# Value projections by token instead of by feature, and the value blocks of one layer put last

## The chip, the cores and the metric

One core of a Trainium2 chip runs the whole kernel in one launch. The metric is the device time of an execution in microseconds (us). The engines are named as in the profile: PE multiplies matrices, ACT is the scalar engine, DVE the vector engine, SP here only issues the loads of weights.

## What is computed

Two decoder blocks run over 256 tokens of 1024 features (the latents), a pooling and gating layer and then a layer with sparse attention and retention, each with a feed-forward part. Two further blocks follow that also carry 256 context tokens: one with differential attention, one with grouped attention, each between two half-weight feed-forward parts, all modulated by rows that one small projection makes from a condition (adaLN). The parts that matter here:

```python
z = h @ w_in                                    # the retention layer (odd_mixer)
q, kc, vc, ks, vs, kw, vw, gt, rq, rk, rv, rg = jnp.split(z, splits, axis=-1)
...
def project(t):                                 # differential layer, for latents and context
    q, k, v = jnp.split(t @ w_in, [...], axis=-1)
q, k, v = project(h)
qc, kc, vc = project(hc)
q, k = apply_rope_2(q, cos, sin), apply_rope_2(k, cos, sin)
...
sc = jnp.einsum('blhid,bkhid->bihlk', qb, kb) * scale
p = jax.nn.softmax(sc, axis=-1)
p = p[:, 0] - lam_full * p[:, 1]
o = jnp.einsum('bhlk,bkhd->blhd', p, vb)        # sums over the tokens k
...
m = jax.nn.silu(cond) @ w + b                   # adaLN, 72 blocks of weights
```

The last product sums over tokens, so as an operand on PE the values need the tokens on the partitions. The other projections are used with the features there.

## The kernel before

**Weights.** All weights come as blocks of 1 MB (128 x 2048 numbers) through a ring of four slots, RAW. `load_weights` (L202) has SP issue block n when block n-4 is done (`block_done`). A projection is made of three products of rounded operands: ACT writes the rounded weights (`splits`, L223), DVE the rest in two halves (L230, and L243 in `other_half`), and PE adds high by high, high by low and low by high. One block is 48 matmuls L264, the weights 128 x 128 stationary and 256 tokens moving, for two tiles of 128 features. `landed` holds PE until the halves are there. Modulation blocks need no splitting: `modulation` (L1103) does eight matmuls per block (L1115), and after each fourth copies a row (L1124, ACT), picks it apart on PE (L1129) and adds on DVE.

**Lanes.** The latents X, the context C and the modulation 'a' are three generators. There is no table of the order: X runs its sequence (`x_sequence`, L1223), and at each `yield` a pacing function (`pace` L1185, `fill` L1170) puts pieces of C and of 'a' between, by a clock that counts 2.9 per half block and 1.2 per modulation block. `need` and `want` run the other lanes until something is there; `hold_bank` (L1217) runs 'a' until its open row is complete and then stops it, since attention takes its bank. C copies a block's result out only when its next block begins (`after`). So a changed number of yields in one sequence moves the others' pieces too.

**Linears.** `linear` (L375) makes features on partitions: both tiles of a block go to one bank, ACT copies it (L412). A call with one block, as X often makes, always takes BANK[0], and so waits for the copy before. `by_token` (L762) then transposes values: four transposes of 128 x 128 to a bank (L769, PE) and a copy (L772, ACT).

**The retention layer.** Its 14 blocks come one by one, between them the two compressions: `hidden_of(kv, h)` (L1448, 16 matmuls with weights of their own, unsplit), after h=1 a copy (L1456, ACT), `finish` (L1461 on PE, a gelu L1463 on ACT), and `blocks_of` (L1436, DVE) for the next. The retention's values are blocks 9 and 10. After block 12 come 8 transposes, `hold_bank`, and the sparse attention in 16 units (L1571).

**The differential layer.** X takes its blocks in the order 4 to 11 (keys, values) and 0 to 3 (queries); keys and queries are turned by ropes, which need a swap of halves (`swap_halves`, L746 and L747, issued from ACT) and DVE (`turn_halves`, L758), one step before each block. Then the 16 value transposes and `attend` (first matmuls L935). C takes keys, values, queries, then its 16 transposes in four groups with a yield after each. In the last layer, C makes only keys and values, two blocks, which X asks for with `want` before its attention.

## Time and profile before

| | |
|---|---|
| median of 3 runs | 2716.85 us (2714.37 to 2720.96) |
| profiled execution, first to last instruction | 2725.8 us; a time around it is not given |
| PE busy | 2528.6 us, 93% |
| DVE busy | 1707.1 us, 63% |
| ACT busy | 1248.6 us, 46% |
| mean granted clock of PE | 0.966 |

Busy times overlap between engines. PE's matmuls are pipelined: a matmul's row gives 0.28 us, while the next starts 0.12 us after it; so what one costs is read from start to start. In brackets behind a row stands how long its engine sat idle before it, and what it waited for.

### The profile page before, as it was taken

What the parts mean: (1) busy time and instruction counts of PE and PEld (TensorE: products, weight loads), DVE (VectorE), ACT (ScalarE), POOL (GpSimd) and SP (SyncE); (2) the same over time, 40 slices, a digit from 0 to 9 for tenths busy, and PEclk for the clock granted to TensorE, in tenths of its full rate; (3) what the DMA queues carried; (4) which work ended last, traced back from release to release, by engine and by line L of the source; (5) the groups of instructions that cost most, each with busy time, mean ns of one, the idle gap of its engine ahead of it and who ended that gap; (6) DMA issues with size and microseconds to landing.
All of it is one profiled execution on the core that took longest, in us unless ns stands there. A gap on an engine that the chain in (4) does not pass through costs nothing.

```text
span 2725.8 us, 48854 instructions
## 1 busy us (share of the span) xinstructions
PE 2528.6 (93%) x20780; PEld 2395.9 (88%) x20780; DVE 1707.1 (63%) x2804; ACT 1248.6 (46%) x1697; POOL 1.2 (0%) x6
## 2 busy tenths in 40 slices
PE   6799997999999999999888998999999999887998
PEld 5689996888998999999887898999999999756997
DVE  6565574656766565566767576577655557646655
ACT  4443453444544444445445554455444345435443
POOL 0000000000000000000000000000000000000000
PEclk9899999999999999999898999999999999888999
DMA  6456656533555665544351344555545555363453
GB/s 218 181 200 242 241 203 229 189 109 124 186 202 216 236 226 196 211 147 154 132 174 52 120 171 154 185 175 173 179 170 179 180 177 183 114 215 137 170 178 116
DMA packets 71591, 480.14 MB, mean 176 GB/s; under 512 B 8784, under 2 KB 9296, under 8 KB 17744
## 3 DMA queue, kind: packets, MB, share of 16 engines
q1 hardware_dynamic: 66240, 468.74, 48.8%
q10 hardware_dynamic: 5136, 8.28, 1.0%
q8 instruction: 166, 2.72, 0.4%
q14 instruction: 49, 0.40, 0.0%
HBM read 471.48 MB, written 1.05 MB: 173 GB/s over the span
## 4 chain that ended last, share of the span: by engine, by line
PE 73%; DVE 13%; ACT 7%; DMA 4%; issue 3%; ACTq 0%; DVEq 0%
PE bank L264 64%; ACT whi L223 4%; DVE wlo L243 2%; DMA raw<-w_main 2%; DVE wlo L230 2%; PE bank L1115 2%; DMA raw<-w_down 1%; PE bank L997 1%; PE bank L935 1%; DVE ARX L686 1%; DVE HX L637 1%; DVE tmpx L631 1%; PE bank L985 1%; PE bank L553 0%; PE bank L1639 0%
## 5 line engine op out<-in xcount | busy, mean ns | idle before, releaser
L264 PE MATMUL bank<-HNX_hi,whi 128*128 128x256 f32 x2968 | 866.2, 293 | 64.3 <-DVE wlo L243 24.4
L223 ACT ACTIVATE whi<-raw 128x2048 fp32r<-128x2048 f32 (+1 forms) x378 | 705.5, 1868 | 334.6 <-PE bank L264 149.4
L264 PE MATMUL bank<-HNX_hi,wlo 128*128 128x256 f32 x2968 | 849.8, 287 | 0.0
L264 PE MATMUL bank<-HNX_lo,whi 128*128 128x256 f32 x2968 | 834.6, 286 | 0.0
L230 DVE TENSOR_TENSOR wlo<-raw,whi 128x1024 fp32r<-128x1024 f32 (+1 forms) x378 | 453.4, 1199 | 570.1 <-ACT whi L223 569.5
L264 PEld LDWEIGHTS bank<-HNX_hi,whi 128*128 128x128 f32 x2968 | 582.4, 196 | 91.7 <-issue 50.7
L264 PEld LDWEIGHTS bank<-HNX_hi,wlo 128*128 128x128 f32 x2968 | 583.1, 196 | 0.0
L264 PEld LDWEIGHTS bank<-HNX_lo,whi 128*128 128x128 f32 x2968 | 573.2, 196 | 1.1 <-issue 0.9
L243 DVE TENSOR_TENSOR wlo<-raw,whi 128x1024 fp32r<-128x1024 f32 (+1 forms) x378 | 450.8, 1193 | 0.0
L264 PE MATMUL bank<-HNC_hi,whi 128*128 128x256 f32 x1344 | 390.2, 290 | 11.6 <-DVE tmpc L448 4.5
L264 PE MATMUL bank<-HNC_lo,whi 128*128 128x256 f32 x1344 | 381.7, 284 | 0.0
L264 PE MATMUL bank<-HNC_hi,wlo 128*128 128x256 f32 x1344 | 381.6, 284 | 0.0
L264 PE MATMUL bank<-GX_hi,whi 128*128 128x256 f32 x1056 | 302.6, 287 | 4.0 <-DVE wlo L243 3.9
L264 PE MATMUL bank<-GX_lo,whi 128*128 128x256 f32 x1056 | 298.7, 283 | 0.0
L264 PE MATMUL bank<-GX_hi,wlo 128*128 128x256 f32 x1056 | 298.6, 283 | 0.0
L264 PEld LDWEIGHTS bank<-HNC_hi,whi 128*128 128x128 f32 x1344 | 259.2, 193 | 22.5 <-issue 7.9
L264 PEld LDWEIGHTS bank<-HNC_lo,whi 128*128 128x128 f32 x1344 | 259.4, 193 | 0.6 <-issue 0.2
L264 PEld LDWEIGHTS bank<-HNC_hi,wlo 128*128 128x128 f32 x1344 | 259.2, 193 | 0.0
L264 PEld LDWEIGHTS bank<-GX_hi,whi 128*128 128x128 f32 x1056 | 202.4, 192 | 10.4 <-DVE wlo L243 7.8
L264 PEld LDWEIGHTS bank<-GX_lo,whi 128*128 128x128 f32 x1056 | 202.5, 192 | 0.1
L264 PEld LDWEIGHTS bank<-GX_hi,wlo 128*128 128x128 f32 x1056 | 202.4, 192 | 0.0
L465 ACT ACTIVATE GX_hi<-tmpx 128x512 fp32r<-128x512 f32 x66 | 41.7, 632 | 250.0 <-DVE tmpx L461 250.0
(349 smaller groups left out, 2923.7 us busy)
## 6 DMA issues: line engine op xcount, KB each, us to landing
raw<-w_main SPq DMA_DIRECT2D x270, 1024.0 KB, 4.8
raw<-w_ada SPq DMA_DIRECT2D x72, 1024.0 KB, 4.8
raw<-w_down SPq DMA_DIRECT2D x72, 1024.0 KB, 4.9
raw<-w_down SPq DMA_DIRECT2D x36, 768.0 KB, 4.2
raw<-w_cmp SPq DMA_DIRECT2D x4, 1024.0 KB, 4.8
tmpx<-ARX ACTq DMA_DIRECT2D x18, 128.0 KB, 4.8
tmpx<-ARX ACTq DMA_DIRECT2D x32, 64.0 KB, 4.7
HX<-x_in SPq DMA_DIRECT2D x2, 512.0 KB, 6.0
```

The lines of the kernel that those rows point to most:

```text
L223: NS.activation(WHI[q % HIS][:, 0:size], RAW[m % SLOTS][:, 0:size], ACT.Copy).then_inc(sems["w_hi"], 1)
L230: NV.tensor_tensor(WLO[m % SLOTS][:, 0:half], RAW[m % SLOTS][:, 0:half], WHI[q % HIS][:, 0:half].bitcast(fp32), SUB)
L243: NV.tensor_tensor(WLO[m % SLOTS][:, half:size], RAW[m % SLOTS][:, half:size], WHI[q % HIS][:, half:size].bitcast(fp32), SUB).then_inc(sem ...
L264: return NT.matmul(dst, (WHI[ordinal[n] % HIS], WLO[n % SLOTS])[w][:, k * 2 * P + col:k * 2 * P + col + P], x[xp][:, kx, :], start=start, ...
L465: NS.activation(g[0], S.TMP[p % 2][:, :], ACT.Copy).then_inc(hi.sem, 1)
L631: NV.tensor_tensor(S.TMP[k % 2][:, 0:T], S.Y[:, k, :], S.wide_y[:, 0:T], MUL).then_inc(sc.sem, 1)
L637: NV.tensor_tensor(S.H[:, k, :], S.H[:, k, :], S.TMP[k % 2][:, 0:T], ADD).then_inc(re.sem, 1)
L686: NV.scalar_tensor_tensor(S.Y[:, k, :], S.H[:, k, :], gain(k), S.wide_h[:, 0:T], MUL, MUL).then_inc(no.sem, 1)
L935: mm = NT.matmul(bank[:, c0 + c * T:c0 + (c + 1) * T], q[pr, :], k[pr, :], start=True, stop=True)
L985: mm = NT.transpose(turn_bank[:, c * P:(c + 1) * P], PB[w % 3][:, 0, c * P:(c + 1) * P], ident)
L997: mm = NT.matmul(out_bank[:, 0:P], v, PT[b][:, c * P:(c + 1) * P], start=c == 0, stop=c == len(vs) - 1)
L1115: mm = NT.matmul(bank[32 * g:32 * g + 32, 0:T], CCOL[:, k, 6 - 2 * r:38 - 2 * r], RAW[n % SLOTS][:, k * T:(k + 1) * T], start=r == 0 and k ...
```

## The change

Three places make their values in another way: the retention's values (blocks 9 and 10), X's values and C's values of the differential layer (blocks 8 to 11 each). Now the normed tokens are the stationary operand (128 features x 128 tokens) and the weights move, 512 columns in one matmul; the result has tokens on partitions. A block holds 512 features of the output and half of the input, so two blocks add up in two banks, one for each half of the tokens. Each block is 24 matmuls (3 products, 4 parts of 128 input features, 2 halves of tokens). The two copies per pair of blocks go straight to where attention reads. All 40 transposes and the 10 copies L772 behind them go; the host arranges these weights differently. X's value blocks in the differential layer come last, after the queries, with the rope steps between as a hook; their first pair uses banks 2 and 3, the second 0 and 1. In the retention layer, both value blocks stand where block 9 stood, and nothing where block 10 stood; the retention's values and outputs swap memory.

```diff
+            def token_tiles(S, n, banks, ks, start, stop, signal=None):
+                landed(n)
+                for m in range(2):
+                    for j, (k, kx) in enumerate(ks):
+                        for w, xp in ((0, 0), (1, 0), (0, 1)) if pe else ():
+                            weights = (WHI[ordinal[n] % HIS], WLO[n % SLOTS])[w][:, k * W_TOK:(k + 1) * W_TOK]
+                            mm = NT.matmul(banks[m][:, :], S.HN[xp][:, kx, m * P:(m + 1) * P], weights, start=start and j == 0 and (w, xp) == (0, 0),
+                                           stop=stop and j == len(ks) - 1 and xp == 1)
+                    if pe and m == 0 and signal is not None:
+                        mm.then_inc(signal.sem, 1)
+                    if m == 0:
+                        splits(n, False, apart=True)
+                        opened[0] = S.tag
+                        yield ("d",)
+                    opened[0] = None
+                other_half()
+                if pe:
+                    mm.then_inc(sems["block_done"], 1)
+
+            def tokens(S, name, block, n_halves, dst, ready=(), hook=None):
+                marks = []
+                for h in range(n_halves):
+                    banks = S.pair if S.lag else (S.tiles[2 * (h % 2)], S.tiles[2 * (h % 2) + 1])
+                    tile = up(f"{S.tag}_tile")
+                    for c in range(2):
+                        if hook is not None:
+                            hook()
+                        yield ("D",)
+                        n = take(S.tag, "w_main", MAIN[name] + block + 2 * h + c)
+                        if c == 0:
+                            settle(S)
+                            on(pe, *ready, *(free.get(b.name) for b in banks))
+                        yield from token_tiles(S, n, banks, [(k, 4 * c + k) for k in range(4)], c == 0, c == 1, tile if c else None)
+                    def job(h=h, n=n, banks=banks, tile=tile):
+                        for m in range(2):
+                            ev = up(f"{S.tag}_evac")
+                            if on(act, done(n) if m else tile, *free.get((S.tag, "dst"), ())):
+                                NS.activation(dst(h, m), banks[m][:, :].rearrange("p (a q) -> p a q", a=4), ACT.Copy).then_inc(ev.sem, 1)
...
                 hidden_of(0, 0, blk)
-                z_v = yield from linear(X, "od_in", [(9, 18)], Z)
+                rv = yield from tokens(X, "od_in", 9, 1, lambda h, m: RV[:, :, m, :])
                 yield ("D",)
                 hid, finish = hidden_of(0, 1, blk)
                 blk = blocks_of(1, hid)
                 for t in range(0, 4, 2):
                     roped = turn(Z[:, t:t + 2, :], *ROT, side[t // 2], t // 2, z_q[-1])
-                z_v = yield from linear(X, "od_in", [(10, 20)], Z)
                 finish()
...
-                RV = ROPES.rearrange("p (a q) -> p a q", a=8)
-                rv = by_token([Z[:, 18 + h, c * P:(c + 1) * P] for h in range(4) for c in range(2)], RV, side[:2], z_v[-1], roped)
                 hold_bank()
...
-                for b, at in [(7, 14), (8, 16), (9, 18), (10, 20), (11, 22), (0, 0), (1, 2), (2, 4), (3, 6)]:
+                for b, at in [(7, 14), (0, 0), (1, 2), (2, 4), (3, 6)]:
+                    rope()
                     z = yield from linear(X, "da_in", [(b, at)], Z)
...
+                vt = (yield from tokens(X, "da_in", 8, 2, lambda h, m: VTX[:, 8 * m + 4 * h:8 * m + 4 * h + 4, :], hook=rope))[-1]
...
-                vt = by_token([Z[:, 16 + h, c * P:(c + 1) * P] for c in range(2) for h in range(8)], VTX, side, z_v)
                 want("kv0")
                 hold_bank()
...
-                zv = yield from linear(C, "da_in", [(8 + b, 8 + 2 * b) for b in range(4)], Z)
+                zv = yield from tokens(C, "da_in", 8, 2, lambda h, m: VC[:, 8 * m + 4 * h:8 * m + 4 * h + 4, :])
+                vt = zv[-1]
...
-                for h in range(4):
-                    c = h // 2
-                    vt = by_token([Z[:, 8 + 4 * (h % 2) + j, c * P:(c + 1) * P] for j in range(4)], VC[:, 4 * h:4 * h + 4, :], (BANK[6 + h % 2],), zv[-1])
-                    yield ("L", 1.0)
```

Since the lanes are interleaved by counting, the change also moves work that it does not name. Three places follow. Lines of the changed kernel are higher: by one up to L293 of before, by 48 from there to the retention layer, by 49 within it and 46 in its attention; its value matmuls are L302 and their copies L335.

**ACT in the retention layer, around the first compression, before** (whi: rounded weights; sqx is the copy L1456):

```order
L223 ACTIVATE whi2<-raw2 128x2048
L412 ACTIVATE ARX<-bank0 128x512
L1456 ACTIVATE sqx<-bank4 128x128
L223 ACTIVATE whi0<-raw1 128x2048
L412 ACTIVATE ARX<-bank0 128x512
L1463 ACT_TABLE_LOAD
L1463 ACTIVATE ARX<-bank4 128x30
L223 ACTIVATE whi1<-raw0 128x2048
L412 ACTIVATE ARX<-bank0 128x512
```

And of the changed kernel (L224 is L223 of before, L460 is L412, L1172 is L1124, L1505 is L1456, L1512 is L1463):

```order
L224 ACTIVATE whi2<-raw1 128x2048
L1172 ACTIVATE rows<-bank5 128x256
L335 ACTIVATE ARX<-bank2 128x4x128
L335 ACTIVATE ARX<-bank3 128x4x128
L224 ACTIVATE whi0<-raw2 128x2048
L1505 ACTIVATE sqx<-bank4 128x128
L1512 ACT_TABLE_LOAD
L1512 ACTIVATE ARX<-bank4 128x30
L224 ACTIVATE whi1<-raw1 128x2048
```

The split that stood behind the copy L1456 now stands ahead of it, and the two value copies come first.

**PE at the end of the retention layer's projections, before**, from the last matmuls of block 12 (HNX: latents, HNC: context):

```order
L264 MATMUL bank0<-HNX_lo,whi2 128x256
L264 MATMUL bank0<-HNX_hi,wlo2 128x256
L769 MATMUL bank2<-VEC,ARX 128x128 x4
L769 MATMUL bank3<-VEC,ARX 128x128 x4
L1129 MATMUL bank5<-VEC,rows 128x8 x2
L264 MATMUL bank7<-HNC_hi,whi0 128x256
```

And of the changed kernel (L265 is L264 of before, L1163 is L1115, L1177 is L1129):

```order
L265 MATMUL bank0<-HNX_lo,whi2 128x256
L265 MATMUL bank0<-HNX_hi,wlo3 128x256
L1163 MATMUL bank5<-raw0,CCOL 32x256 x8
L1163 MATMUL bank5<-raw1,CCOL 32x256 x8
L1163 MATMUL bank5<-raw2,CCOL 32x256 x8
L1177 MATMUL bank5<-VEC,rows 128x8 x2
L265 MATMUL bank7<-HNC_hi,whi0 128x256
```

The eight transposes are gone, and three modulation blocks stand before the picking matmuls; in all, four modulation blocks more run in this layer, and four fewer in the feed-forward part that follows.

**ACT at the end of the last layer's projections, before**, with X's last block (L223, L412) and C's two (ARC and KC from bank 6):

```order
L691 ACTIVATE HNC_hi<-ARC,MOD 128x256 x2
L223 ACTIVATE whi0<-raw3 128x2048
L412 ACTIVATE ARX<-bank0 128x512
L746 DMA tmpx1<-ARX 64x512
L747 DMA tmpx1<-ARX 64x512
L880 ACTIVATE SMALL<-bank3,VEC 128x4
L870 ACTIVATE ARX<-ARX 128x512
L412 ACTIVATE ARC<-bank6 128x512
L412 ACTIVATE KC<-bank6 128x512
L772 ACTIVATE VC<-bank6 128x512
L786 ACTIVATE tmpc1<-KC 128x512
```

And of the changed kernel (L794 and L795 are the swaps L746 and L747, L820 is L772, L834 is L786, L918 is L870, L928 is L880):

```order
L224 ACTIVATE whi2<-raw2 128x2048
L460 ACTIVATE ARC<-bank6 128x512
L224 ACTIVATE whi0<-raw3 128x2048
L460 ACTIVATE ARX<-bank0 128x512
L794 DMA tmpx0<-ARX 64x512
L795 DMA tmpx0<-ARX 64x512
L928 ACTIVATE SMALL<-bank3,VEC 128x4
L918 ACTIVATE ARX<-ARX 128x512
L460 ACTIVATE KC<-bank6 128x512
L820 ACTIVATE VC<-bank6 128x512
L834 ACTIVATE tmpc1<-KC 128x512
L847 ACTIVATE tmpc0<-bank7,VEC 128x4
```

C's first block (copy to ARC) now stands before X's last two copies, and C's copies to KC and VC before X's last one.

## Rows read from the trace of the kernel before

**Rows 1.** The page, part 4, the chain that ended last, by line:
```profile
PE bank L264 64%; ACT whi L223 4%; DVE wlo L243 2%; DMA raw<-w_main 2%; DVE wlo L230 2%; PE bank L1115 2%; DMA raw<-w_down 1%; PE bank L997 1%; PE bank L935 1%; DVE ARX L686 1%; DVE HX L637 1%; DVE tmpx L631 1%; PE bank L985 1%; PE bank L553 0%; PE bank L1639 0%
```

**Rows 2.** Busy time by stretch: us; PE, PEld, DVE, ACT, POOL busy; clock; DMA share; GB/s:
```profile
436.00:516.00 80.00, 68.88 (x655) 63.38 (x655) 38.51 (x47) 30.99 (x34) 0.00 (x0) 0.94 0.71 250
1302.00:1350.00 48.00, 44.56 (x309) 39.67 (x310) 35.41 (x70) 22.90 (x33) 0.00 (x0) 0.86 0.35 116
1350.00:1429.00 79.00, 68.74 (x581) 67.15 (x580) 55.59 (x85) 38.38 (x52) 0.00 (x0) 0.98 0.55 180
```

**Rows 3.** Timeline of PE in a dense stretch: start, us, engine, line, operation:
```profile
1099.74 0.28 PE L264 MATMUL bank<-HNX_lo,whi 128*128 128x256 f32 x1
1099.86 0.28 PE L264 MATMUL bank<-HNX_hi,wlo 128*128 128x256 f32 x1
```

**Rows 4.** Timeline of PE, plain f32 with 512 columns, after the last latent projection:
```profile
2370.11 1.02 PE L898 MATMUL bank<-sqx,VEC 128*128 128x512 f32 x2
...
2370.97 0.95 PE L876 MATMUL bank<-VEC,ARX 128*128 128x1 f32 x8
```

**Rows 5.** Groups by line of PE, the context's transposes: busy us, mean ns | idle before:
```profile
L769 PE MATMUL bank<-VEC,ARC 128*128 128x128 f32 x20 | 3.1, 278 | 0.7 <-ACT KC L412 0.7
```

**Rows 6.** Timeline of ACT in the retention layer:
```profile
450.00 0.28 ACT L1456 ACTIVATE sqx<-bank 128x128 f32<-128x128 f32 x1 [0.79 <-PE bank L1448]
...
457.20 1.91 ACT L223 ACTIVATE whi<-raw 128x2048 fp32r<-128x2048 f32 x1 [6.93 <-DMA raw<-w_main]
...
460.92 0.20 ACT L1463 ACTIVATE ARX<-bank 128x30 f32<-128x30 f32 x1
```

**Rows 7.** Timeline of PE in the retention layer:
```profile
461.25 0.97 PE L1448 MATMUL bank<-raw,ARX 128*32 128x128 f32 x28 [3.52 <-ACT ARX L1463]
...
511.13 1.04 PE L769 MATMUL bank<-VEC,ARX 128*128 128x128 f32 x8
...
512.42 0.36 PE L264 MATMUL bank<-HNC_hi,whi 128*128 128x256 f32 x1
...
515.45 0.28 PE L1571 MATMUL bank<-ARX 64*128 64x15 f32 x1
```

**Rows 8.** One load of SP's timeline, and the page, part 6, all of its kind:
```profile
449.99 0.33 SPq L208 DMA_DIRECT2D raw<-w_main  x1
...
raw<-w_main SPq DMA_DIRECT2D x270, 1024.0 KB, 4.8
```

**Rows 9.** Groups by line of DVE: first low halves, and the blocks of L1436:
```profile
L230 DVE TENSOR_TENSOR wlo<-raw,whi 128x1024 fp32r<-128x1024 f32 x342 | 418.9, 1225 | 533.8 <-ACT whi L223 533.2
...
L1436 DVE TENSOR_TENSOR ARX<-ARX 64x480 f32<-64x480 f32 x4 | 3.9, 963 | 1.0 <-PE bank L1448 0.9
```

**Rows 10.** Timeline of PE, the context's last two blocks and the attention:
```profile
2376.17 0.55 PE L264 MATMUL bank<-HNC_hi,whi 128*128 128x256 f32 x1 [4.25 <-DVE HNC_lo L700]
...
2384.94 0.36 PE L264 MATMUL bank<-HNC_hi,whi 128*128 128x256 f32 x1 [0.73 <-ACT ARC L412]
...
2405.85 0.77 PE L935 MATMUL bank<-ARX 128*128 128x256 f32 x1 [3.42 <-DVE ARX L758]
```

**Rows 11.** Groups by line of PE, the modulation blocks, 16 records each:
```profile
L1115 PE MATMUL bank<-raw,CCOL 128*32 128x256 f32 x1152 | 80.2, 397 | 0.8 <-DVE HNX_lo L721 0.8
```

**Rows 12.** Timeline of PE, end of the differential layer's projections:
```profile
1420.46 1.48 PE L769 MATMUL bank<-VEC,ARX 128*128 128x128 f32 x12
...
1428.97 0.81 PE L935 MATMUL bank<-ARX 64*128 64x256 f32 x2 [3.75 <-DVE ARX L758]
```

**Rows 13.** Timeline of PE, the same step of three units of its attention:
```profile
1442.78 0.42 PE L997 MATMUL bank<-ARX 128*128 128x128 f32 x1
...
1463.72 0.27 PE L997 MATMUL bank<-ARX 128*128 128x128 f32 x1
...
1472.05 0.27 PE L997 MATMUL bank<-ARX 128*128 128x128 f32 x1
```

**Rows 14.** The page, part 6, the swaps for the ropes:
```profile
tmpx<-ARX ACTq DMA_DIRECT2D x32, 64.0 KB, 4.7
```

More of the change, by code:

```diff
@@ L16 @@
 BLK = KD * 2 * P
+W_TOK = 4 * P
 NEG = -1.0e30
@@ new lines, in tokens @@
+            def tokens(S, name, block, n_halves, dst, ready=(), hook=None):
[17 more added lines that the diff above has]
+                                NS.activation(dst(h, m), banks[m][:, :].rearrange("p (a q) -> p a q", a=4), ACT.Copy).then_inc(ev.sem, 1)
+                            free[banks[m].name] = ev
+                            marks.append(ev)
+                    after(S, job)
+                settle(S)
+                return marks
@@ L1365, in x_sequence @@
                 Z = piece(27, T)
+                RV = Z[:, 18:22, :].rearrange("p h (c q) -> p h c q", c=2)
                 PBS = piece(6, T)
@@ L1540, in x_sequence @@
                 RSC = [TMPX[b][:, 0:T + P] for b in range(2)]
-                RO = Z[:, 18:22, :]
+                RO = ROPES.rearrange("p (a q) -> p a q", a=4)
                 S01, SC, RB, TB, OB = BANK[0:2], BANK[2], BANK[3], BANK[4], BANK[5]
@@ L1548, in retention @@
                     if stage == 0:
-                        if on(pe, rv, roped, free.get(RB.name)):
+                        if on(pe, rv[-1], roped, free.get(RB.name)):
                             NT.matmul(RB[:, 0:T], Z[:, 14 + h, 0:P], Z[:, 10 + h, :], start=True, stop=True)
@@ L1556, in retention @@
                         if on(pe, retained[0], free.get(RB.name)):
-                            NT.matmul(RB[:, 0:T], RV[:, 2 * h, :], RSC[b][:, 0:T], start=True, stop=False)
-                            NT.matmul(RB[:, P:T], RV[:, 2 * h + 1, :], RSC[b][:, T:T + P], start=False, stop=True).then_inc(did.sem, 1)
+                            NT.matmul(RB[:, 0:T], RV[:, h, 0, :], RSC[b][:, 0:T], start=True, stop=False)
+                            NT.matmul(RB[:, P:T], RV[:, h, 1, :], RSC[b][:, T:T + P], start=False, stop=True).then_inc(did.sem, 1)
                         if on(act, did):
@@ L1687, in x_sequence @@
                 piece = carve(ARX, AX_HN, AX_HN + AX_G)
-                Z = piece(24, T)
+                Z = piece(16, T)
+                VTX = piece(16, P)
                 PB = [piece(2, 2 * T) for _ in range(3)]
@@ L1691, in x_sequence @@
                 CS = piece(2, T)
-                VTX = ARX[:, 0:16 * P].rearrange("p (a q) -> p a q", a=16)
                 in_tab = up("in_tab", 16)
@@ L1712, in turn_next, with rope @@
                     return turn_halves(Z[:, t:t + 2, :], moved, *ROT, j)
-                for b, at in [(7, 14), (8, 16), (9, 18), (10, 20), (11, 22), (0, 0), (1, 2), (2, 4), (3, 6)]:
+                roped = None
+                def rope():
+                    nonlocal roped
                     if moving:
@@ L1716, in x_sequence @@
                     swap_next()
+                for b, at in [(7, 14), (0, 0), (1, 2), (2, 4), (3, 6)]:
+                    rope()
                     z = yield from linear(X, "da_in", [(b, at)], Z)
[L1718 to L1724 removed]
+                    todo += [(z1[-1], 12), (z[-1], 14)] if b == 7 else [(z[-1], at)]
+                vt = (yield from tokens(X, "da_in", 8, 2, lambda h, m: VTX[:, 8 * m + 4 * h:8 * m + 4 * h + 4, :], hook=rope))[-1]
                 swap_next()
@@ L1958, in down_blocks, with token_blocks @@
     return w.reshape(KF, P, 4, 256).transpose(2, 1, 0, 3).reshape(4, P, KF * 256)
+def token_blocks(w):
+    return w.reshape(2, 4, P, -1, W_TOK).transpose(3, 0, 2, 1, 4).reshape(-1, P, BLK)
 def gate_up_blocks(gate, up):
@@ L2034 @@
             gate_up_blocks(I["ffn_w_gate"][0], I["ffn_w_up"][0]),
-            main_blocks(od_in), main_blocks(I["od_w_out"][0][rows]),
+            main_blocks(od_in[:, :18 * P]), token_blocks(od_in[:, 18 * P:22 * P]), main_blocks(od_in[:, 22 * P:]), main_blocks(I["od_w_out"][0][rows]),
             gate_up_blocks(I["ffn_w_gate"][1], I["ffn_w_up"][1]),
-            gate_up_blocks(F2[0, 0][:, :F], F2[0, 0][:, F:]), main_blocks(da_in), main_blocks(I["da_w_out_2"][0]),
+            gate_up_blocks(F2[0, 0][:, :F], F2[0, 0][:, F:]), main_blocks(da_in[:, :2 * D]), token_blocks(da_in[:, 2 * D:]), main_blocks(I["da_w_out_2"][0]),
             gate_up_blocks(F2[0, 1][:, :F], F2[0, 1][:, F:]),
```

7 lines of the change are left out of this document (removed).

## The prediction

> **What bounds the kernel now.** The page comes first: of the chain that ended last, 64% of the span is the projection line L264 on PE, and the next line has 4% [rows 1]. So the general rule here is that an instruction taken off PE is worth its pitch and one taken off ACT or DVE is worth nothing, unless that engine is late at one place. Next I cut the span into the stretches that the change touches [rows 2]: the retention layer (436 to 516 us, PE busy 68.88 of 80) and the latents' projections of the differential layer (1350 to 1429, 68.74 of 79). PE stands still 10 to 11 us in each, and there the order of the work counts, not the amount. Then I read the timelines of those places and of the last projections before the final attention.
>
> **Width of the matmul.** A value block before is 48 matmuls of 256 columns, one every 0.12 us [rows 3], 5.76 us. After, it is 24 of 512 columns: the same 12,288 columns. No matmul of rounded operands with 512 columns is in this trace. Upper end: twice 0.12, nothing gained. Lower end: the norm's two records of plain f32 with 512 columns take 0.43 us each (2370.11 to 2370.97, [rows 4]). If all of that is columns, and the rounded operands' columns pass twice as fast, as half of 0.43 for 256 against 0.12 suggests, 256 of them take 0.107 and 0.013 is left per instruction, an estimate; 24 instructions fewer then save 0.32 us a block. I take this end, since the nearest row is one of wide matmuls at full rate. Two blocks of the retention layer stand behind waits and count nothing; four of the context save 1.3, four of the latents 1.3. The Trainium skill (TensorE: Matmul & The Clock Gate, "Back-to-back issue gap") gives columns over 2.4 GHz plus about 2.5 ns, 109 ns for 256 columns and 216 for 512; the trace's 120 ns for 256 does not agree. By that rule the eight blocks would save about 0.5 us together and not 2.6, and the sum would be 2 us less.
>
> **The transposes.** The context's 16 transposes before its attention go, one group of four between blocks: they are most of L769 on ARC, 3.1 us busy [rows 5]: 16 of its 20 records, some 2.5 us with their overlap. I take 2.0. The latents' and the retention's are counted below, with the waits in which they lie.
>
> **The retention layer loses.** The value blocks 9 and 10 become one call, so `hidden_of(0, 1)`, `finish` and `hidden_of(1, 0)` come after both blocks. Two things follow.
>
> First, the order on ACT: the split of the weights that come after stands ahead of the copy L1456 and the gelu L1463 (first order excerpt). Before, the copy ran at 450.00, the split waited 6.93 us for its load until 457.20, and the gelu ran at 460.92 [rows 6]; PE waited 3.52 us for it and went on at 461.25 [rows 7]. After, that load waits for the slot of a modulation block that stands behind the second value block. The two blocks end near 455; with 7.2 us, the time from issue to use of a load that follows another closely (449.99 to 457.20, [rows 6, 8]; the median of all is 4.8, [rows 8]), the split starts near 462 and ends at 464. The copy follows, and on DVE both low halves, 1.2 us each, now stand before the pair L1436, 1.0 each [rows 9]: `hidden_of(1, 0)` can start near 468.4. That is 7.2 us later than 461.25, one modulation block of 1 us included. The end of the last linear moves with it, from 511.13 to about 518.5.
>
> Second, the burst at the end (second excerpt). Three modulation blocks of about 1.0 us now run there in a row and only then the picking matmuls L1129, which wait for the copy L1124. On ACT that copy stands behind two splits whose loads can only be issued when the last linear (time T) and the first modulation block (T+1.2) have freed their slots. Loads of 4.8 to 7.3 us put the second landing at T+8.5, its split ends at T+10.4, the picking matmuls start at T+10.8. Then comes the context's half block, 3.0 us at a granted clock of 0.94 in that stretch [rows 2, 7] and some 1.5 more after a stop this long (a block took 8.0 instead of 5.76 us after a stop of 4.25: 2376.17 to 2384.94 less a wait of 0.73, [rows 10]). With 0.4 for picking, attention starts at T+15.7; before it was 515.45 less 511.13, 4.3. So 11.4 more. Together the layer loses 18.6. Ends: 12, if the first lag is swallowed by later waits on DVE's low halves, and 24, if a third load queues behind.
>
> **What comes back.** Four modulation blocks are gone from the latents' next feed-forward part, which PE bounds: 80.2 us over 72 blocks, four times 1.1 [rows 11], 4.4.
>
> The latents' differential layer: before, PE ended the last linear at 1420.46, transposed 16 times, and started attention at 1428.97 after a wait of 3.75 for the last rope [rows 12], 8.5 us. After, the value blocks come last, the ropes run under them, and only the second bank's copy (0.6 us) and a start are left, 1.0: 7.5 gained. The tail's idle time is 8.5 less some 2 for the transposes, 6.5; outside it the stretch idles 10.3 less 6.5, 3.8 us, and 1302 to 1350 another 3.4 [rows 2]; I put much of it down to linears that wait for BANK[0], which the value blocks don't use. Half is 3.5 (ends 0 and 7). With the pitch 1.3: 12.3.
>
> The context runs ahead. Counted in the two orders, four of its half blocks more stand among the latents' attention of this layer, which starts filling two units earlier. A unit without them takes (1463.72 less 1442.78) over 4, 5.24 us; with two of them 8.33 (1463.72 to 1472.05) [rows 13]; alone they cost 5.76. Two units: 2 times (5.24 + 5.76 - 8.33), 5.3. Low end 2, if those units then wait for splits.
>
> Final projections (third excerpt): the two context blocks that came after the latents' last block now stand between the latents' blocks. Before, 35.7 us went from 2370.11 to attention at 2405.85, with a wait of 4.25, that slow block (8.0) and a last wait of 3.42 [rows 4, 10]. After, the two blocks cost 11.5 in the stream, and from the latents' end there remain a copy 0.6, two norm steps of 1.9, a swap of 4.7 us [rows 14] and two DVE turns of about 1: 11 to 12. So 12 gained (5 to 15).
>
> **Sum.** Lost 18.6; back 4.4 + 2.0 + 1.3 + 12.3 + 5.3 + 12.0 = 37.3. Net 18.7 us faster. The page gives the profiled execution's span, 2725.8, and nothing around it; it lies 9 us (0.3%) above the median of the three runs, 2716.85, so I carry the difference over almost unscaled, 18.6: **2698.2 us**. A difference under 0.3%, 8 us, can't be told from none here.
>
> **Rivals.**
> - *Kept order, no catch.* Blocks of the context done earlier meet the same points where that lane waits: in both orders it has finished the same number of half blocks some twenty latent blocks after the attention. If the filled units and the final stretch then only move their waits, 17.3 fall out and 1.4 is left: 2715.5. For it: the final start is bound by swap and turn on DVE. Against: the 2.3 us of the slow block and its 4.25 before are plainly lost time.
> - *The retention layer hardly waits.* If the loads land as the lone 4.8 us and the splits run when they land, the loss is 6 and not 19: 2686. Against it is the pair's 7.2.
> - *Wide matmuls are slow.* The side of slower. If 512 moving columns of rounded operands go at the 0.43 us of the plain ones [rows 4], a value block takes 10.3 us instead of 5.76; ten blocks cost 45.6, the 2.6 of pitch go, and 18.6 faster turn into 29.6 slower: 2746.4. It decides from the pitch at which the other terms, 16.0, are used up by 240 matmuls: 0.067 above 0.24, 0.31 us. Against: in rounded operands 256 columns take 0.12, where half of the plain 0.43 is 0.215, and no row ties that to the width.
> - *Wide matmuls are quick.* If an instruction costs 0.12 whatever its width, eight blocks save 23.0 (24 times 0.12 each) where I count 2.6, and it ends near 2678. The 0.43 of the plain ones speaks against it. The same section of the Trainium skill states about 131 ns for a sustained stream of 512-column matmuls with weight loads, which is this case; no run here shows it.
>
> **How the numbers follow.** Of the forecast's own terms the loss can move 6 either way, the gains up by 5 or down by 15 (each by its ends above); taken as independent, with the root of the squares, that is 2690 to 2715: chance 0.52. No catch 0.19, hardly waits 0.16, slow 0.08, quick 0.01; 0.04 for something later that I do not see, taken as slower. Most of the second case lies within 0.3%; some of the forecast's upper end does too, and a quarter of the no-catch case lies past it on the fast side. Faster by over 0.3%: 0.69, within 0.3%: 0.19, slower: 0.12. The range of 8 in 10 is 2681 to 2720: it leaves out the slow and the quick case and the outer tails.
>
> **What would show it.** In the profile after: the value line's matmuls at a pitch of 0.226; `hidden_of(1, 0)`'s wait for the gelu up from 3.5 us to about 9; a wait of some 7 us before the picking matmuls near 525; the latents' attention about 1 us after their last value block; the last attention 12 us after the last block. It is wrong if the wide pitch exceeds 0.24, if the retention layer's attention starts before 528, or if the final stretch keeps its 35 us.

## The result and the profile after

| | before | after |
|---|---|---|
| median, 4 runs each | 2718.16 us (2714.37 to 2720.96) | 2697.53 us (2697.20 to 2698.25) |
| ratio | | 0.9919, 95% interval 0.9907 to 0.9932 |
| profiled execution, span | 2725.8 | 2695.9 |
| PE busy | 2528.6 | 2507.8 |
| DVE, ACT busy | 1707.1, 1248.6 | 1706.4, 1242.5 |
| mean granted clock | 0.966 | 0.969 |

The forecast was 2698.2. The two profiles differ by 29.9 us, the medians by 20.6: the first profile of before was a long execution (first experiment below), so where the text says so, stages are compared with a second one, of 2718.4 (e1).

The chain that ended last, by line, as [rows 1], of the changed kernel (its lines are up to 49 higher: L265 is L264 of before, L302 the new value matmul):

```profile
PE bank L265 65%; ACT whi L224 3%; DMA raw<-w_main 2%; DVE wlo L244 2%; PE bank L302 2%; PE bank L1163 2%; DVE wlo L231 2%; PE bank L1045 1%; DMA raw<-w_down 1%; PE bank L983 1%; DVE HX L685 1%; DVE ARX L734 1%; DVE tmpx L679 1%; PE bank L1033 1%; DMA tmpx<-ARX 0%
```

PE's projections still set the time. Next the first stretch of [rows 2], us, then busy times of PE, PEld, DVE, ACT and POOL, clock, DMA share, GB/s:

```profile
436.00:516.00 80.00, 64.65 (x590) 55.98 (x594) 33.15 (x43) 22.54 (x27) 0.00 (x0) 0.91 0.68 248
```

It got worse: PE busy 64.65 of 80, it was 68.88. The other two stretches of [rows 2] can't be read off by equal times, since the work in them has moved. So the places one by one. PE with 512 columns, as [rows 3]:

```profile
1411.63 0.39 PE L302 MATMUL bank<-whi,HNX_lo 128*128 128x512 f32 x1
1411.86 0.39 PE L302 MATMUL bank<-whi,HNX_hi 128*128 128x512 f32 x1
1412.09 0.39 PE L302 MATMUL bank<-wlo,HNX_hi 128*128 128x512 f32 x1
1412.31 0.39 PE L302 MATMUL bank<-whi,HNX_lo 128*128 128x512 f32 x1
```

Start to start 0.227 us, (1412.31 - 1411.63) / 3; 0.226 was expected. Next the retention layer on ACT, as [rows 6] (L1505 is the copy L1456, L1512 the gelu, L335 a value copy, L1172 the copy of a modulation row):

```profile
452.19 0.60 ACT L335 ACTIVATE ARX<-bank 128x512 f32<-128x512 f32 x1 [2.12 <-PE bank L302]
...
459.38 1.91 ACT L224 ACTIVATE whi<-raw 128x2048 fp32r<-128x2048 f32 x1 [6.59 <-DMA raw<-w_main]
...
461.19 0.26 ACT L1505 ACTIVATE sqx<-bank 128x128 f32<-128x128 f32 x1
...
462.77 0.20 ACT L1512 ACTIVATE ARX<-bank 128x30 f32<-128x30 f32 x1
...
520.57 1.91 ACT L224 ACTIVATE whi<-raw 128x2048 fp32r<-128x2048 f32 x1 [4.10 <-DMA raw<-w_main]
523.09 1.91 ACT L224 ACTIVATE whi<-raw 128x2048 fp32r<-128x2048 f32 x1 [0.61 <-DMA raw<-w_main]
524.91 0.37 ACT L1172 ACTIVATE rows<-bank 128x256 f32<-128x256 f32 x1
```

The load that the split at 459.38 waits for, on SP:

```profile
453.22 0.33 SPq L209 DMA_DIRECT2D raw<-w_main  x1
```

And on PE, as [rows 7] (L1510 is `finish`, L1497 the compression, L1163 modulation, L1177 picking, L1617 the start of attention):

```profile
461.51 0.42 PE L1510 MATMUL bank<-VEC,sqx 128*128 128x30 f32 x1 [5.56 <-ACT sqx L1505]
...
465.63 1.28 PE L1497 MATMUL bank<-raw,ARX 128*32 128x128 f32 x18 [3.49 <-DVE ARX L1485]
...
515.76 2.80 PE L1163 MATMUL bank<-raw,CCOL 128*32 128x256 f32 x48
525.33 1.02 PE L1177 MATMUL bank<-VEC,rows 128*128 128x8 f32 x4 [6.77 <-ACT rows L1172]
526.20 0.56 PE L265 MATMUL bank<-HNC_hi,whi 128*128 128x256 f32 x1
...
531.57 0.28 PE L1617 MATMUL bank<-ARX 64*128 64x15 f32 x1
```

What the order said is there to be seen. The split at 459.38 waited 6.59 us for its load, and the copy L1505, the gelu and the compression stand behind it: the compression starts at 465.63 and not 461.25. PE's two waits before it are 5.56 and 3.49 us, 9.05 together; about 9 were expected, in one wait for the gelu. The second one ends with the blocks of L1436 (here L1485) on DVE. At the end PE finishes three modulation blocks, then waits 6.77 us for the copy L1172, which stands on ACT behind two splits; 15.8 us from the last projection (515.76) to attention (531.57), where there were 4.3.

The end of the differential layer's projections, as [rows 12] (L983 is L935):

```profile
1418.43 0.39 PE L302 MATMUL bank<-whi,HNX_lo 128*128 128x512 f32 x1
1419.60 0.49 PE L983 MATMUL bank<-ARX 64*128 64x256 f32 x2 [0.78 <-ACT ARX L335]
...
1426.51 0.81 PE L983 MATMUL bank<-ARX 64*128 64x256 f32 x2 [4.83 <-DVE SMALL L991]
```

The last value matmul starts at 1418.43, attention at 1419.60; 8.5 us have become 1.2. Then a new wait of 4.83 us stands before the second score matmuls. The last projections, as [rows 4, 10] (L946 is L898):

```profile
2366.47 1.02 PE L946 MATMUL bank<-sqx,VEC 128*128 128x512 f32 x2
...
2376.31 0.77 PE L983 MATMUL bank<-ARX 128*128 128x256 f32 x1 [3.88 <-DVE ARX L806]
```

From the last block to attention it is 2366.47 to 2376.31, 9.8 us; it was 35.7. The context's two blocks have gone ahead; they cost 11.5 us where they stand now, so 14.3 of the 25.9 are gained.

### The profile page after: what moved, and what is told of

Same layout as the page of the kernel before. It is cut to its first block, busy times and chain, and to the rows that moved or that the text cites. A ratio compares the mean times of both kernels' runs of the same rounds, so it can differ in the third digit from the quotient of the medians.

```text
span 2695.9 us, 48269 instructions
## 1 busy us (share of the span) xinstructions
PE 2507.8 (93%) x20500; PEld 2368.0 (88%) x20500; DVE 1706.4 (63%) x2804; ACT 1242.5 (46%) x1687; POOL 1.2 (0%) x6
## 4 chain that ended last, share of the span: by engine, by line
PE 75%; DVE 12%; ACT 6%; DMA 4%; issue 3%; ACTq 0%; DVEq 0%
PE bank L265 65%; ACT whi L224 3%; DMA raw<-w_main 2%; DVE wlo L244 2%; PE bank L302 2%; PE bank L1163 2%; DVE wlo L231 2%; PE bank L1045 1%; DMA raw<-w_down 1%; PE bank L983 1%; DVE HX L685 1%; DVE ARX L734 1%; DVE tmpx L679 1%; PE bank L1033 1%; DMA tmpx<-ARX 0%
## 5 line engine op out<-in xcount | busy, mean ns | idle before, releaser
L265 PE MATMUL bank<-HNX_hi,whi 128*128 128x256 f32 x2872 | 832.9, 291 | 46.0 <-DVE wlo L244 19.1
L224 ACT ACTIVATE whi<-raw 128x2048 fp32r<-128x2048 f32 (+1 forms) x378 | 705.6, 1868 | 337.5 <-PE bank L265 154.5
L265 PE MATMUL bank<-HNX_hi,wlo 128*128 128x256 f32 x2872 | 819.4, 286 | 0.0
L265 PE MATMUL bank<-HNX_lo,whi 128*128 128x256 f32 x2872 | 804.8, 286 | 0.0
L265 PEld LDWEIGHTS bank<-HNX_hi,whi 128*128 128x128 f32 x2872 | 560.5, 195 | 71.3 <-issue 39.4
L265 PEld LDWEIGHTS bank<-HNX_hi,wlo 128*128 128x128 f32 x2872 | 561.1, 195 | 0.0
L265 PEld LDWEIGHTS bank<-HNX_lo,whi 128*128 128x128 f32 x2872 | 552.0, 195 | 0.7 <-issue 0.5
L265 PE MATMUL bank<-HNC_hi,whi 128*128 128x256 f32 x1280 | 372.8, 291 | 8.4 <-DVE tmpc L496 5.3
L265 PE MATMUL bank<-HNC_lo,whi 128*128 128x256 f32 x1280 | 365.1, 285 | 0.0
L265 PE MATMUL bank<-HNC_hi,wlo 128*128 128x256 f32 x1280 | 364.7, 285 | 0.0
L265 PE MATMUL bank<-GX_hi,whi 128*128 128x256 f32 x1056 | 302.7, 287 | 4.2 <-DVE wlo L244 4.2
L265 PE MATMUL bank<-GX_lo,whi 128*128 128x256 f32 x1056 | 298.7, 283 | 0.0
L265 PE MATMUL bank<-GX_hi,wlo 128*128 128x256 f32 x1056 | 298.6, 283 | 0.0
L265 PEld LDWEIGHTS bank<-HNC_hi,whi 128*128 128x128 f32 x1280 | 248.2, 194 | 18.5 <-issue 7.2
L265 PEld LDWEIGHTS bank<-HNC_lo,whi 128*128 128x128 f32 x1280 | 248.6, 194 | 0.9 <-issue 0.7
L265 PEld LDWEIGHTS bank<-HNC_hi,wlo 128*128 128x128 f32 x1280 | 248.5, 194 | 0.0
L265 PEld LDWEIGHTS bank<-GX_hi,whi 128*128 128x128 f32 x1056 | 202.4, 192 | 10.4 <-DVE wlo L244 7.0
L265 PEld LDWEIGHTS bank<-GX_lo,whi 128*128 128x128 f32 x1056 | 202.5, 192 | 0.1
L265 PEld LDWEIGHTS bank<-GX_hi,wlo 128*128 128x128 f32 x1056 | 202.4, 192 | 0.0
L265 PE MATMUL bank<-GC_hi,whi 128*128 128x256 f32 x528 | 154.4, 292 | 5.3 <-DVE wlo L244 1.7
```

What stands on the lines that cost most here:

```text
L224: NS.activation(WHI[q % HIS][:, 0:size], RAW[m % SLOTS][:, 0:size], ACT.Copy).then_inc(sems["w_hi"], 1)
L265: return NT.matmul(dst, (WHI[ordinal[n] % HIS], WLO[n % SLOTS])[w][:, k * 2 * P + col:k * 2 * P + col + P], x[xp][:, kx, :], start=start, ...
```

## The experiments

The ratios are to the kernel before, run on the same chip. "The change" is the changed kernel, 2697.5 us.

**1. The kernel before again (e1).** No edit.

> The kernel before, unchanged, profiled a second time. Its first profile spans 2725.8 us and lies 9 us above the median of its runs, the changed kernel's (2695.9) lies 1.6 below its own; the traces differ by 29.9 us where the medians differ by 20.6. Theory: the 9 us belong to that one execution and sit in one or two places where PE stands still and its granted clock falls, the end of the last projections (35.7 us from 2370.11 to 2405.85) first; this profile then spans 2715 to 2720 and that place takes 26 to 32 us. Rival: the profile of this kernel is always 9 us longer than its runs; then it spans 2725 again and every stage repeats within 1 us.

Measured: 2720.24, span 2718.4. The theory had the time of a profile right and the place wrong: from the norm behind the last block to the last attention it takes 35.7 us again (2362.68 to 2398.35). Of the 7.4 us between the two profiles, 5 lie in a feed-forward part with the same 329 matmuls, shown here for the first profile and then for the second:

```profile
795.00:842.00 47.00, 41.22 (x329) 39.35 (x329) 32.73 (x53) 23.72 (x35) 0.00 (x0) 0.93 0.55 195
```

```profile
794.00:836.00 42.00, 38.12 (x329) 36.43 (x329) 32.67 (x53) 23.03 (x35) 0.00 (x0) 1.00 0.59 207
```

47.0 us at a clock of 0.93 against 42.0 at 1.00. PE waited 5.8 us there for low halves (the rounded remainders, wlo, that DVE writes) in the first and 3.9 in the second. So single executions of one kernel differ by such amounts, and a stage has to be compared between several profiles.

**2. Only the retention layer by token (e2).**

```diff
                 hidden_of(0, 0, blk)
-                z_v = yield from linear(X, "od_in", [(9, 18)], Z)
+                rv = yield from tokens(X, "od_in", 9, 1, lambda h, m: RV[:, :, m, :])
...
```

> Only the retention layer's values by token, as in the change; the differential layer as before. Theory (order of the work): attention of that layer starts 16 us later, as in the trace of the change, the next feed-forward part gives 4 back by chance of its waits, and the four modulation blocks missing later give 4.2: 6 to 12 us slower than before, 2724 to 2730. Rival (fewer PE columns and no transposes are what counts): 8 transposes and two wide blocks save 2 us, so 0 to 3 us faster.

Measured: 2734.02, ratio 1.0052 (1.0039 to 1.0064). Slower, by 14 us where 6 to 12 were expected; attention starts at 532.3, where the second profile of before has 516.0. By itself this part of the change is a loss.

**3. Only the differential layer by token (e3).** The other half of the diff.

> Only the differential layer's values by token, with the latents' value blocks last; the retention layer as before. Theory: the retention layer's part is a loss of 6 to 12 in the change, so this kernel runs at 2685 to 2692. Rival (the retention part is free or a gain): 2697 or more.

Measured: 2682.99, ratio 0.9865 (0.9846 to 0.9885). 14.5 us faster than the change, a little more than expected: with e2, the same loss from the other side.

**4. The second value block back in its place (e4).**

```diff
-                rv = yield from tokens(X, "od_in", 9, 1, lambda h, m: RV[:, :, m, :])
-                yield ("D",)
-                hid, finish = hidden_of(0, 1, blk)
...
+                rv = yield from tokens(X, "od_in", 9, 1, lambda h, m: RV[:, :, m, :], tiles=BANK[0:2], middle=first_summed)
```

`first_summed` holds the lines between the two blocks (compression, ropes). The blocks also use banks 0 and 1 instead of 2 and 3.

> The whole change, but in the retention layer the second value block stands where block 10 stood: first value block, compression, ropes, second value block, with banks 0 and 1 open between. The order of the other work is then that of before. Theory: the 16 us loss goes, the modulation blocks run later again (4.2), the 8 transposes (0.9) and the wide matmuls (0.5 for two blocks) are saved: 2683 to 2691, 1 to 2 below the differential part alone. Rival (the wide matmuls themselves, not the order, delay the layer): 2694 or more, and the compression still waits 9 us.

Measured: 2683.09, ratio 0.9860 (0.9842 to 0.9878). The compression's wait is back at what it was, 3.86 us at 460.31 (it was 3.52 at 461.25):

```profile
460.31 0.43 PE L1499 MATMUL bank<-raw,ARX 128*32 128x128 f32 x8 [3.86 <-ACT ARX L1514]
...
512.21 0.36 PE L265 MATMUL bank<-HNC_hi,whi 128*128 128x256 f32 x1 [0.58 <-DVE wlo L244]
```

So the loss came from the order and not from the wide matmuls, which e4 keeps. The time equals e3's: with the order kept, values by token in this layer are worth nothing that can be measured. From the last block to attention it takes 4.2 us without the 8 transposes, 4.4 with them in e1: without them PE waits 0.58 us for the low half of the context's block (512.21).

**5. The modulation stopped earlier (e5).**

```diff
                 z_rk = yield from linear(X, "od_in", [(8, 16)], Z)
+                hold_bank()
```

> The change, with the modulation stopped earlier in the retention layer: after block 8, where its row is complete, and not after block 12; the value blocks stay adjacent. Then no row is open at the end and three modulation blocks, the copy and the picking do not stand before attention. Theory: of the 16 us lost in that layer 11.5 are this burst (515.76 to 531.57 against 4.3 before); four modulation blocks run later instead, 4.2: 6 to 9 us faster than the change, 2688 to 2692, attention 4 to 6 us after the last block, 5 us above the version with the second block in place. Rival (the wait is for the context's loads and only changes its name): under 3 us, 2695 or more.

Measured: 2688.89, ratio 0.9884 (0.9865 to 0.9903). PE goes from the latents' last matmul (HNX) into the context's half block (HNC) and attention (L1618) without a stop:

```profile
515.86 0.28 PE L265 MATMUL bank<-HNX_hi,wlo 128*128 128x256 f32 x1
515.98 0.28 PE L265 MATMUL bank<-HNC_hi,whi 128*128 128x256 f32 x1
...
518.95 0.28 PE L1618 MATMUL bank<-ARX 64*128 64x15 f32 x1
```

Attention comes 3.1 us after the last block, and the time is 8.6 us less than the change's. So of the 14.5 that the layer loses, this burst is about 8.6. The other 5.8, to e4, fit the compression's wait, which is still there, but this split is rough: the intervals of e4 and e5 overlap, and in the traces attention starts only 3.7 us later here than in e4 (515.24).

**6. The wide matmuls cut in two (e6).**

```diff
-                            mm = NT.matmul(banks[m][:, :], S.HN[xp][:, kx, m * P:(m + 1) * P], weights, ...
+                            for half in range(2):
+                                cols = slice(half * T, half * T + T)
+                                mm = NT.matmul(banks[m][:, cols], S.HN[xp][:, kx, m * P:(m + 1) * P], weights[:, cols], ...
```

> The change with every matmul of 512 columns cut into two of 256, same operands, same order. Theory (columns fill the time, an instruction costs some 10 ns): the pitch in the trace goes from 0.231 to 0.239 for 512 columns, 192 of them on PE's path: 1 to 3 us slower, 2699 to 2700.5. Rival (width matters beyond that, as the page on the tensor engine has it for a stream with weight loads): 5 us or more slower.

Measured: 2697.88, ratio 0.9912 (0.9895 to 0.9928), against 0.9919 (0.9907 to 0.9932) for the change: no difference that can be told. Two matmuls of 256 columns per row here:

```profile
1410.37 0.40 PE L304 MATMUL bank<-whi,HNX_hi 128*128 128x256 f32 x2
1410.61 0.40 PE L304 MATMUL bank<-wlo,HNX_hi 128*128 128x256 f32 x2
```

0.24 for 512 columns against 0.227. That would be 2.5 us over 192 matmuls, less than these runs tell apart.

**7. The latents' value blocks before the queries again (e7).**

```diff
-                for b, at in [(7, 14), (0, 0), (1, 2), (2, 4), (3, 6)]:
+                for b, at in [(7, 14), (8, 0), (0, 0), (1, 2), (2, 4), (3, 6)]:
+                    if b == 8:
+                        vt = (yield from tokens(X, "da_in", 8, 2, ..., hook=rope))[-1]
+                        continue
...
-                vt = (yield from tokens(X, "da_in", 8, 2, ..., hook=rope))[-1]
```

> The change with the latents' value blocks back at their old place in the differential layer, before the queries; they stay by token. Theory: the last rope stands behind the last block again, 8 us from its end to attention instead of 1: 5 to 9 us slower than the change, 2703 to 2707. Rival (not the place but the missing transposes and copies made the gain): within 2 us of the change.

Measured: 2706.36, ratio 0.9944 (0.9930 to 0.9959): 8.8 us slower than the change. The wait for the last rope is back (L806 is L758), 8.45 us, longer than before the change since no transposes lie in it:

```profile
1430.59 0.80 PE L983 MATMUL bank<-ARX 64*128 64x256 f32 x2 [8.45 <-DVE ARX L806]
```

**8. The latents' value blocks last, but by feature (e8).** One line of the kernel before.

```diff
-                for b, at in [(7, 14), (8, 16), (9, 18), (10, 20), (11, 22), (0, 0), (1, 2), (2, 4), (3, 6)]:
+                for b, at in [(7, 14), (0, 0), (1, 2), (2, 4), (3, 6), (8, 16), (9, 18), (10, 20), (11, 22)]:
```

> The kernel before with one line changed: the latents' value blocks of the differential layer come after the queries, but by feature, with the 16 transposes behind them. Theory: the ropes run under the value blocks, and between the last block and attention lie a copy (0.6), 16 transposes (2) and the copies behind them (1.2): 4 to 4.5 us instead of 8.5, so 3 to 5 us faster than before. Rival (without the token form the order buys nothing, as the transposes were hidden behind the rope): within 1.5 us of before.

Measured: 2713.47, ratio 0.9978 (0.9968 to 0.9988), 6.0 faster. Last matmul, a copy (0.92), 16 transposes, attention:

```profile
1411.60 0.28 PE L264 MATMUL bank<-HNX_hi,wlo 128*128 128x256 f32 x1
1412.79 1.98 PE L769 MATMUL bank<-VEC,ARX 128*128 128x128 f32 x16 [0.92 <-ACT ARX L412]
1415.62 0.49 PE L935 MATMUL bank<-ARX 64*128 64x256 f32 x2 [0.85 <-issue]
```

4.0 us where it was 8.5. So of what the place brings (8.8 us in e7), some 6 need no values by token.

**9. Four empty yields put back (e9).** In the change the context's transposes are gone, and with them four yields of its sequence. So its later half blocks are placed earlier among the latents' work; this is called the context's lead. e9 takes it away again, on e3:

```diff
                 yield ("L", 1.0)
+                for h in range(4):
+                    yield ("L", 1.0)
```

> The version with only the differential layer by token (e3), and four empty yields put back into the context's sequence where its transposes stood: no work is added, but the pacing counts as before, and in the order of the instructions the context's lead (4 half blocks in the latents' attention, 8 later, its last two blocks among the latents' last ones) is gone. Theory: the lead, not the token form, makes the gain of 17 to 20 us after the latents' attention has begun; the time rises from 2683 to 2700 to 2704. Rival (the lead only moves waits, and the gain comes from transposes and wide matmuls): 2683 to 2687.

Measured: 2704.04, ratio 0.9934 (0.9921 to 0.9948), against 2682.99 and 0.9865 for e3: 21 us by the medians, 19 by the ratios, for four yields that issue nothing. From the start of the latents' attention in the differential layer to the start of the last attention e9 takes 974.7 us (1408.22 to 2382.88) and e3 953.1 (1413.94 to 2367.09): the whole difference lies there. The two traces show where. First e9, the norm after the latents' attention (L601 to the next L265) and the end of the last projections:

```profile
1618.14 0.59 PE L601 MATMUL bank<-sqx,VEC 128*128 128x256 f32 x2
1624.38 0.55 PE L265 MATMUL bank<-HNX_hi,whi 128*128 128x256 f32 x1 [5.64 <-ACT HNX_hi L739]
...
2346.94 1.02 PE L946 MATMUL bank<-sqx,VEC 128*128 128x512 f32 x2
...
2352.99 0.55 PE L265 MATMUL bank<-HNC_hi,whi 128*128 128x256 f32 x1 [4.25 <-DVE HNC_lo L748]
...
2382.88 0.77 PE L983 MATMUL bank<-ARX 128*128 128x256 f32 x1 [3.42 <-DVE ARX L806]
```

And e3 in the same places:

```profile
1631.41 0.59 PE L601 MATMUL bank<-sqx,VEC 128*128 128x256 f32 x2
1631.66 0.47 PE L265 MATMUL bank<-GC_hi,whi 128*128 128x256 f32 x1
...
2358.05 1.02 PE L946 MATMUL bank<-sqx,VEC 128*128 128x512 f32 x2
...
2367.09 0.76 PE L983 MATMUL bank<-ARX 128*128 128x256 f32 x1 [3.42 <-DVE ARX L806]
```

Without the lead PE has nothing after the norm's sums and stands still for 5.64 us, till the latents are normed; with it the context's next blocks (GC) follow at once. At the end the lead turns 35.9 us, from 2346.94 to 2382.88, into 9.0; 11.5 of that are the context's two blocks themselves, which now stand earlier. Busy times of 52 us around the norm, e9 and then e3 (columns as above):

```profile
1594.00:1646.00 52.00, 43.81 (x357) 42.03 (x357) 39.84 (x73) 26.32 (x33) 0.00 (x0) 0.93 0.40 142
```

```profile
1600.00:1652.00 52.00, 49.57 (x421) 48.28 (x420) 42.91 (x80) 27.07 (x38) 0.00 (x0) 1.00 0.45 159
```

PE 43.81 at clock 0.93 against 49.57 at 1.00.

**10. The four yields taken from the kernel before (e10).**

```diff
                     vt = by_token([Z[:, 8 + 4 * (h % 2) + j, c * P:(c + 1) * P] for j in range(4)], VC[:, 4 * h:4 * h + 4, :], (BANK[6 + h % 2],), zv[-1])
-                    yield ("L", 1.0)
```

> The kernel before with four lines less: the yields behind the context's four groups of transposes. All values stay by feature, all transposes stay. The order then has the same lead of the context as the change. Theory: 15 to 20 us faster than before, 2699 to 2705. Rival (the lead needs the shorter work to be worth anything): 2715 or more.

Measured: 2698.97, ratio 0.9918 (0.9904 to 0.9933). One line, all values by feature, and as much as the whole change gains (which has the retention layer's loss in it). All fourteen traces fall into two groups by the lead: from attention to attention as in e9 it takes 974.7 to 976.9 us without it (before, e1, e2, e8, e9) and 953.1 to 956.9 with it.

**11. Both orders, no values by token (e11).** The edits of e8 and e10 together.

> The kernel before with two edits of the order and no token form: the four yields gone (e10) and the latents' value blocks last (e8). Theory: the gains add, 15 to 20 and 6: 2694 to 2699; what is left to the differential layer by token (e3, 2683) is 11 to 16 and belongs to transposes, their copies and bank waits, more than the 7 that the terms of the sum give them. Rival: the gains overlap, since both move the context in the latents' attention: 2699 or more.

Measured: 2695.29, ratio 0.9901 (0.9886 to 0.9917). The two ratios' gains, 0.0022 and 0.0082, sum to 0.0104; here it is 0.0099, so within the intervals they add. It is no slower than the change.

**12. The latents by token, the context by feature (e12).** As e11, with the latents' `tokens` of the change; the context's values come from blocks of their own in the old layout.

> As e11 (order of the change, four yields gone), but the latents' values of the differential layer by token and last; the context's stay by feature with their 16 transposes. It lies between e11 (2695.3, none by token) and e3 (2683.0, both). Theory from the traces of those two: the context's part is 4 us, the latents' 6 to 8 (the 16 transposes and copies after the last block, and the wide matmuls), so 2686 to 2690. Rival (the context's transposes, alone on PE between blocks, make most of it): 2691 or more.

Measured: 2683.54, ratio 0.9860 (0.9842 to 0.9877), as e3, and faster than the 2686 to 2690 expected. So the context's values by token bring nothing measurable once the yields are gone; the latents' bring about 11 us (5 to 17 by the two intervals). The traces give them 7 between the start of their projections and attention (attention 10.8 us earlier than in e11, 3.9 of it already there before those projections): 2.7 in the tail, 1.2 us instead of 3.9, and much of the rest in the waits for the copy L412 that stand before each of e11's four value blocks (0.37, 0.84, 0.87 and 0.73 us). Where the other 4 come from stays open; executions of one kernel differ by that much.

## Why the prediction was right

**The sum.** 18.6 us were forecast, 20.6 measured, with an interval of 18.5 to 25.3 by the ratio. The terms, with what the traces show (second profile of before, 2718.4, against the change, 2695.9, apart by 22.5; 0.9 us lie outside these stretches). Stretches begin at the start of the last matmul of the block before them, so they can be 0.1 to 0.2 us longer than above. Each is one execution against one, and holds all that happens in it, not only what the term names:

| term | forecast | measured |
|---|---|---|
| compression behind the split | +7.2 | +4.4 (465.63 less 461.25, first profile) |
| burst before attention | +11.4 | +11.6 (16.0 less 4.4) |
| four modulation blocks, the context's transposes and pitch | -7.7 | -6.3, from that attention through the latents' next 50 blocks |
| latents' tail | -7.5 | -7.6 (8.8 less 1.2) |
| waits and pitch of their projections | -4.8 | -5.7, from those 50 blocks to the last projection matmul |
| context ahead, in the attention | -5.3 | +1.1 (12.6 less 11.5) |
| end of the last projections | -12.0 | -14.3 (35.8 less 10.0 less 11.5) |
| context ahead, elsewhere | none | -4.8 (the rest of 18.0 between the two attentions) |

**Right.** The order decides, and it was read from the order of the instructions with the durations of before: the retention layer's two lags, the last rope under the value blocks, the context's two blocks. e2 to e5 and e7 to e10 undo or do these alone, and each moves the time the way that was expected, e2, e3 and e8 by more. The compression's lag was sized 2.8 us too large: the load before the split was taken to be issued near 455 and to need 7.2 us; it was issued at 453.22 and its split began 6.16 later. The term of the waits came out near its size, but only in part by its mechanism: the waits for the copy of BANK[0] (L412) fall from 2.44 us (0.73, 0.37 and 1.34 in e1) to 0.73, 1.7 where 3.5 had been counted.

**The rivals.** "No catch", that blocks done ahead only move their waits, is refuted as a whole by e9 and e10: four yields, 19 to 22 us. Inside the attention it had it right, as shown below. "The retention layer hardly waits": it waits as forecast. "Wide matmuls are slow" or "quick": 0.227, far from 0.12 and 0.43 and a little under the 0.24 of two matmuls of 256 columns; e6 shows that this difference can't be told in the time. The Trainium skill (TensorE: Matmul & The Clock Gate, "Back-to-back issue gap") gives about 216 ns for 512 columns as the gap of an isolated matmul, and about 131 ns for a sustained stream with weight loads. The 227 ns of this trace agree with neither.

**Wrong: the term of the units of attention.** "Four of its half blocks more stand among the latents' attention ..., 5.3." They stand there, and attention got no cheaper for its work: from its start to the next latent block it takes 163.5 us, 12.6 more than in the second profile of before, for four half blocks that cost 11.5 alone. The same stretch of e9, which lacks the lead, and then of the change:

```profile
1408.22:1559.14 150.92, 137.14 (x1032) 125.89 (x1033) 105.70 (x200) 80.87 (x145) 0.00 (x0) 0.93 0.28 98
```

```profile
1419.60:1583.11 163.51, 148.40 (x1128) 136.55 (x1129) 111.56 (x204) 85.06 (x149) 0.00 (x0) 0.94 0.29 104
```

PE stands still for 13.8 us without the lead and 15.1 with it: two units more are filled, and the waits have moved. One cause is that the lead brings the context's norm onto DVE between the first two units. DVE in the change, between a row maximum's end (L1012) and the next reduction (L1009):

```profile
1422.10 0.17 DVE L1012 TENSOR_SCALAR SMALL<-SMALL 128x2 f32<-128x2 f32 x1
1422.18 0.42 DVE L679 TENSOR_TENSOR tmpc<-ARC,bank 128x256 f32<-128x256 f32 x1
...
1424.29 0.48 DVE L748 SCALAR_TENSOR_TENSOR HNC_lo<-ARC,MOD,HNC_hi 128x256 fp32r<-128x256 f32 x1
1424.69 1.28 DVE L1009 TENSOR_REDUCE SMALL<-bank 128x1 f32<-128x512 f32 x2
```

Seven steps of the context, 2.5 us (1422.18 to 1424.69), while PE waits 4.83 us for the second scores (1426.51); in e9 it waits 2.33 there. What was to be gained here came in the two norms after the attention and after the next feed-forward part, which I had not priced: there the context runs on where PE had stood still (5.64 us in e9). The latents' norm before the last projections gives some of it back, by the same cause as in the attention: steps of the context's norm stand between its own on DVE. The change, and then the second profile of before:

```profile
2298.15 0.80 PE L601 MATMUL bank<-diagx,VEC 128*128 128x256 f32 x1 [3.98 <-DVE diagx L594]
2303.63 0.80 PE L601 MATMUL bank<-sqx,VEC 128*128 128x256 f32 x1 [4.26 <-DVE sqx L594]
```

```profile
2310.12 0.48 PE L553 MATMUL bank<-diagx,VEC 128*128 128x256 f32 x1 [0.63 <-DVE diagx L546]
2313.68 0.79 PE L553 MATMUL bank<-sqx,VEC 128*128 128x256 f32 x1 [2.86 <-DVE sqx L546]
```

Waits of 8.2 us where there were 3.5. Between the starts of the two attentions, 974.7 us in the second profile of before and 956.7 in the change, 18.0 are gained; I had 17.3. The order of the work was the right mechanism, but 5.3 of its gain was put in the wrong place, and the lag of the compression was too large; that these errors cancel to within 2 us is luck.

**What beats both.** e3, e4 and e12, 2683 us, 1.4% under before and 0.5% under the change: the differential layer as changed, the retention layer's order left alone.

## What to carry to other kernels

Where lanes are interleaved by counting yields, a rewrite of one part changes the order of all, and that can be worth more than the work saved: compare the orders first, and try the empty edit (yields put back or taken out) before crediting the new form. Before moving a producer, ask what stands behind it in each in-order queue; here a copy behind a split, and that behind a load whose slot came free late, twice in one layer, cost 14 to 15 us. Among independent blocks, put last what needs no more work after it, so that the slow chain of another product runs under it.

## What was not expected of the hardware

Two executions of one kernel took 47.0 and 42.0 us for the same 329 matmuls, with loads of modulation weights landing in 6.1 and 4.8 us (medians of two loads each) and granted clocks of 0.93 and 1.00. Waits longer by 1.9 us came with 3.1 us more of PE busy time for the same matmuls. The chip of the first execution isn't on record, so a difference between chips isn't excluded; but on the one chip of e1 the kernel before took 2715 to 2727 us in nine executions. So the time of a stage full of close waits is not one number, and the runs of e3, e4 and e12 spread over 2676 to 2689, while the change's four runs lie within 1.1 us.
